# SSD stage: where the norm's sums live in PSUM, and in which groups the decays are formed

## What was changed

The norm's sum and its inverse root move from bank 5 (scores) to bank 6 (state product). The scores of step n+1 are issued ahead of y of step n instead of behind it, and no longer wait for the norm's multiply; the state product of the step after a norm waits for that multiply, and the sum waits for the state update. The double banks and the exponentials are split by group of four heads instead of by direction, each holding both directions side by side; GpSimd's add and VectorE's multiply run as two halves of 512 with semaphores of their own, for the halves 0 and 1. On VectorE the norm's multiply comes behind the gate's multiply instead of ahead of it.

```diff
--- before.py
+++ after.py
@@ -757,13 +757,13 @@
                            start=True, stop=True)
         mm.then_inc(*sig("s_dH", l, d, n))
 
-    def pe_s_L(pe, l, n, d, c):
-
-        for g in range(2):
-            o_ = pp[d][:, g * 512:(g + 1) * 512]
+    def pe_s_L(pe, l, n, g, c):
+
+        for d in range(2):
+            o_ = pp[g][:, d * 512:(d + 1) * 512]
             pe.matmul(o_, lhsT=RL2[0:102, c * 128:(c + 1) * 128], rhs=RF2[2 * d + g][0:102, :], start=True, stop=False)
             mm = pe.matmul(o_.rearrange("p (h t) -> p h t", h=4), lhsT=ident_b, rhs=mnegb[:, d * 128:(d + 1) * 128].unsqueeze(1).to_broadcast([128, 4, 128]), start=False, stop=True)
-        mm.then_inc(*sig("s_L", l, n, d))
+        mm.then_inc(*sig("s_L", l, n, g))
 
     def pe_s_W(pe, l, n, d, c):
 
@@ -800,10 +800,8 @@
         sq, _ = nsum[(l, i)]
         nt = s_norm_tiles(l)[i][1] * 128
         pe.wait_ge(*at("s_sq", l, i))
-        if i > 0:
-            pe.wait_ge(*at("s_fin", l, i - 1))
         for m in range(4):
-            mm = pe.matmul(ps[5][:, 256:256 + nt], lhsT=ones_b, rhs=sq[:, m, :], start=m == 0, stop=m == 3)
+            mm = pe.matmul(ps[6][:, 0:nt], lhsT=ones_b, rhs=sq[:, m, :], start=m == 0, stop=m == 3)
         mm.then_inc(*sig("s_sm", l, i))
 
     def s_order(l):
@@ -859,10 +857,12 @@
                 pe_s_L(pe, l, n + 1, 1, rev[n + 1])
                 if n > 0:
                     pe.wait_ge(*at("s_H", l, 1, n - 1))
+                if n - 4 in ends:
+                    pe.wait_ge(*at("s_fin", l, ends[n - 4]))
                 pe_s_dH(pe, l, 1, n, c, ps[6], 256, xwb)
-            pe.wait_ge(*at("s_PT", l, n))
-            if n - 3 in ends:
-                pe_s_sum(pe, l, ends[n - 3])
+            pe.wait_ge(*at("s_PT", l, n, 1))
+            if n + 1 < NB:
+                pe_s_S(pe, l, n + 1, rev[n + 1])
             pe.wait_ge(*at("s_Cw", l, n))
             if n > 0:
                 pe.wait_ge(*at("s_hc", l, n - 1))
@@ -870,13 +870,15 @@
                 pe.wait_ge(*at("s_u", l, n - 1))
             else:
                 pe.wait_ge(*at("s_hb", l, 0, NB - 2))
+            if n - 3 in ends:
+                if n + 1 < NB:
+                    pe.wait_ge(*at("s_H", l, 1, n))
+                pe_s_sum(pe, l, ends[n - 3])
             pe_s_y(pe, l, n, c)
-            if n + 1 < NB:
-                if n - 3 in ends:
-                    pe.wait_ge(*at("s_fin", l, ends[n - 3]))
-                pe_s_S(pe, l, n + 1, rev[n + 1])
         for n in (NB - 3, NB - 2, NB - 1):
             if n in ends:
+                if n - 2 in ends:
+                    pe.wait_ge(*at("s_fin", l, ends[n - 2]))
                 pe_s_sum(pe, l, ends[n])
 
     def keys_of(tb):
@@ -1360,8 +1362,9 @@
         if n - 2 >= s_order(l)[1]:
             dve.wait_ge(*at("s_y", l, n - 2))
         dve.wait_ge(*at("s_S", l, n))
-        dve.tensor_tensor(out=sPT[n % 2][:].rearrange("p (g h t) -> p g h t", g=2, h=4), in0=ps[5][:, 0:256].rearrange("p (g t) -> p g t", g=2).unsqueeze(2).to_broadcast([128, 2, 4, 128]),
-                          in1=sD[n % 2][0][:].rearrange("p (g h t) -> p g h t", g=2, h=4), op=ALU.mult)._wait_ge(*at("s_ds", l, n)).then_inc(*sig("s_PT", l, n))
+        for g in range(2):
+            dve.tensor_tensor(out=sPT[n % 2][:, g * 512:(g + 1) * 512].rearrange("p (h t) -> p h t", h=4), in0=ps[5][:, g * 128:(g + 1) * 128].unsqueeze(1).to_broadcast([128, 4, 128]),
+                              in1=sD[n % 2][g][:, 0:512].rearrange("p (h t) -> p h t", h=4), op=ALU.mult)._wait_ge(*at("s_ds", l, n, g)).then_inc(*sig("s_PT", l, n, g))
 
     def dve_s_u(dve, l, n, c):
         o_ = yT[:, 4:8, c * 128:(c + 1) * 128]
@@ -1373,7 +1376,7 @@
         dve.wait_ge(*at("s_rs", l, i))
         for m in range(4):
             o_ = yT[:, 4 + m, b0 * 128:(b0 + nb) * 128]
-            fin = dve.scalar_tensor_tensor(out=o_, in0=ps[5][:, 256:256 + nb * 128], scalar=convp[:, 28 + m:29 + m], in1=o_, op0=ALU.mult, op1=ALU.mult)
+            fin = dve.scalar_tensor_tensor(out=o_, in0=ps[6][:, 0:nb * 128], scalar=convp[:, 28 + m:29 + m], in1=o_, op0=ALU.mult, op1=ALU.mult)
         fin.then_inc(*sig("s_fin", l, i))
 
     def dve_ssd(dve, l):
@@ -1419,9 +1422,9 @@
             if n + 1 < NB:
                 dve_s_H(dve, l, 1, n, ps[6], 256)
                 dve_s_Cw(dve, l, n + 1, rev[n + 1])
+            dve_s_u(dve, l, n, c)
             if n - 3 in ends:
                 dve_s_fin(dve, l, ends[n - 3])
-            dve_s_u(dve, l, n, c)
             if n + 1 < NB:
                 dve_s_PT(dve, l, n + 1)
         for n in (NB - 3, NB - 2, NB - 1):
@@ -1740,10 +1743,10 @@
         s0, n = CTILES[ti][:2]
         act.activation(out=yT[:, 4 + m, s0:s0 + n], in_=ps[u % 5][:, 0:n], func=AF.Silu)._wait_ge(*at("s_ci", l, u)).then_inc(*sig("s_z", l, u))
 
-    def act_s_D(act, l, n, d):
+    def act_s_D(act, l, n, g):
         if n - 2 >= s_order(l)[1]:
-            act.wait_ge(*at("s_PT", l, n - 2))
-        act.activation(out=sD[n % 2][d][:], in_=pp[d][:, :], func=AF.Exp)._wait_ge(*at("s_L", l, n, d)).then_inc(*sig("s_de", l, n, d))
+            act.wait_ge(*at("s_PT", l, n - 2, g))
+        act.activation(out=sD[n % 2][g][:], in_=pp[g][:, :], func=AF.Exp)._wait_ge(*at("s_L", l, n, g)).then_inc(*sig("s_de", l, n, g))
 
     def act_s_W(act, l, n, d):
         if d == 0 and n - 1 >= s_order(l)[1]:
@@ -1768,8 +1771,8 @@
     def act_s_rs(act, l, i):
         nt = s_norm_tiles(l)[i][1] * 128
         rs = nsum[(l, i)][1]
-        act.activation(out=rs[:], in_=ps[5][:, 256:256 + nt], func=AF.Ln, bias=EPS, scale=1.0 / 512)._wait_ge(*at("s_sm", l, i)).then_inc(*sig("s_ln", l, i))
-        act.activation(out=ps[5][:, 256:256 + nt], in_=rs[:], func=AF.Exp, scale=-0.5)._wait_ge(*at("s_ln", l, i)).then_inc(*sig("s_rs", l, i))
+        act.activation(out=rs[:], in_=ps[6][:, 0:nt], func=AF.Ln, bias=EPS, scale=1.0 / 512)._wait_ge(*at("s_sm", l, i)).then_inc(*sig("s_ln", l, i))
+        act.activation(out=ps[6][:, 0:nt], in_=rs[:], func=AF.Exp, scale=-0.5)._wait_ge(*at("s_ln", l, i)).then_inc(*sig("s_rs", l, i))
 
     def act_ssd(act, l):
         rev, off, ends = s_order(l)
@@ -2017,8 +2020,9 @@
                            in1=decg[:, d, c, :].unsqueeze(2).to_broadcast([128, 4, 64]), op=ALU.mult)._wait_ge(*(at("s_hb", l, 0, n - 1) if d == 0 else at("s_hc", l, n - 1))).then_inc(*sig("s_hm", l, d, n))
 
     def pool_s_ds(pool, l, n):
-        pool.wait_ge(*at("s_de", l, n, 0))
-        pool.tensor_tensor(out=sD[n % 2][0][:], in0=sD[n % 2][0][:], in1=sD[n % 2][1][:], op=ALU.add)._wait_ge(*at("s_de", l, n, 1)).then_inc(*sig("s_ds", l, n))
+        for g in range(2):
+            t = sD[n % 2][g]
+            pool.tensor_tensor(out=t[:, 0:512], in0=t[:, 0:512], in1=t[:, 512:1024], op=ALU.add)._wait_ge(*at("s_de", l, n, g)).then_inc(*sig("s_ds", l, n, g))
 
     def pool_ssd(pool, l):
         rev, off, ends = s_order(l)
```

## What the kernel has to compute

```python
def ssd_chunk_scan(x, bm, cm, dt, a_head, state, with_outputs):
    la = dt * a_head
    def step(h, inp):
        acum = jnp.cumsum(lac, axis=-1)
        a_end = acum[..., -1]
        w = jnp.exp(a_end[..., None] - acum) * dtc
        h_new = jnp.exp(a_end)[..., None, None] * h + jnp.einsum('bhs,bhsp,bhsn->bhpn', w, xc, bc)
        seg = jnp.exp(jnp.where(tri, acum[..., :, None] - acum[..., None, :], -jnp.inf))
        scores = jnp.einsum('bhtn,bhsn->bhts', cc, bc) * seg * dtc[..., None, :]
        y = (jnp.einsum('bhts,bhsp->bhtp', scores, xc)
             + jnp.exp(acum)[..., None] * jnp.einsum('bhtn,bhpn->bhtp', cc, h))
        return h_new, y
...
    def finish(y, xs, p):
        y = (y + d_skip.astype(f32)[:, None] * xs).reshape(bsz, n, SSD_WIDTH)
        return rms_norm(y * jax.nn.silu(p['ssd_z'].astype(f32)), norm_g).astype(p['ssd_z'].dtype)
```

## Baseline

| | before |
|---|---|
| time, 3 runs, us | 2826.53, 3025.25, 3125.41 (median 3025.25) |
| profiled execution: its time, us | 2837.55 |
| profiled execution: span of the slowest core, us | 2836.0 |
| spans of the 8 cores, us | 2813.4 to 2836.0 |
| mean granted TensorE clock, median of die 0 and die 1 | 0.936, 0.932 |
| busy share PE, DVE, ACT, POOL | 84%, 57%, 45%, 22% |
| decays' sum L2021: executions, first and last start, us | 34, 526.2 to 2058.5 |

### Its profile

The page is one execution under the profiler, slowest core; times in us unless marked ns, Lnnn a source line. Parts: engine busy times, 40 slices in busy tenths (PEclk is TensorE's granted clock), DMA queues, the critical chain, the costliest instruction groups (busy, mean ns, idle before and its releaser), DMA issues.

```text
span 2836.0 us, 42287 instructions; the slowest of 8 cores (2813.4 to 2836.0 us)
## 1 busy us (share of the span) xinstructions
PE 2378.6 (84%) x14602; PEld 1211.4 (43%) x14602; DVE 1621.7 (57%) x2784; ACT 1265.8 (45%) x2306; POOL 633.6 (22%) x606
## 2 busy tenths in 40 slices
PE   3788868777678999999995977687776799999998
PEld 3434655434124445554442445453331144444444
DVE  1344877656733566566655437776575445666665
ACT  3554765565683521111135547645557824111112
POOL 1022542555600000000000323425564000000000
PEclk7778989888899999999997989898888999999999
DMA  9440950003305435543402203200033051221202
GB/s 200 165 59 13 93 46 1 9 1 46 45 1 148 54 58 86 74 57 49 61 30 92 37 12 24 16 1 8 1 45 45 1 150 29 45 45 30 45 16 119
DMA packets 167099, 145.76 MB, mean 51 GB/s; under 512 B 59052, under 2 KB 145196, under 8 KB 166640
## 3 DMA queue, kind: packets, MB, share of 16 engines
q0 software_dynamic: 140976, 83.56, 23.5%
q1 hardware_dynamic: 25920, 59.49, 6.2%
HBM read 200.37 MB, written 26.21 MB: 80 GB/s over the span
## 4 chain that ended last, share of the span: by engine, by line
PE 59%; DVE 11%; issue 11%; ACT 9%; POOL 5%; DMA 3%; DVEq 0%; POOLq 0%; ACTq 0%; SPq 0%
PE ps L1018 16%; PE ps L1005 15%; PE ps L987 6%; PE ps L736 4%; PE ps L485 4%; ACT X_PTa L1841 2%; PE ps L956 2%; POOL X_at L1948 2%; DMA Y_wm<-w_mod 1%; DVE Ym_mPT L1290 1%; PE ps L420 1%; DVE W_ntmp L1134 1%; PE ps L630 1%; DVE X_mh L1304 1%; ACT H_hT L1588 1%
## 5 line engine op out<-in xcount | busy, mean ns | idle before, releaser
L1018 PE MATMUL ps<-Y_hid,Y_yT 128*128 128x512 bf16 (+1 forms) x2304 | 494.4, 371 | 20.9 <-DVE X_xT L1525 20.9
L1868 ACT ACTIVATE Y_rl<-ps 128x512 f32<-128x512 f32 (+1 forms) x288 | 164.2, 573 | 716.8 <-PE ps L1005 704.4
L1005 PE MATMUL ps<-H_hT,Y_yT 128*128 128x512 bf16 (+1 forms) x2304 | 481.7, 367 | 2.3 <-DVE X_xT L1484 2.3
L1525 DVE SCALAR_TENSOR_TENSOR X_xT<-ps,C_modp,X_xT 128x512 f32<-128x512 f32 (+1 forms) x576 | 405.4, 720 | 70.6 <-PE ps L1018 34.3
L1507 DVE TENSOR_TENSOR Y_hid<-Y_rl 128x512 bf16<-128x512 f32 (+1 forms) x288 | 189.8, 663 | 316.0 <-ACT Y_rl L1868 315.4
L1018 PEld LDWEIGHTS ps<-Y_hid,Y_yT 128*128 128x128 bf16 x2304 | 225.7, 99 | 266.0 <-issue 30.5
L1005 PEld LDWEIGHTS ps<-H_hT,Y_yT 128*128 128x128 bf16 x2304 | 225.3, 98 | 247.1 <-issue 3.2
L987 PE MATMUL ps<-Y_yT,W_wo 128*128 128x512 bf16 (+1 forms) x864 | 182.7, 375 | 9.9 <-DVEq L396 9.7
L1841 ACT ACTIVATE X_PTa<-ps 128x1024 bf16<-128x1024 f32 x160 | 156.7, 1018 | 44.7 <-PE ps L947 25.4
L485 PE MATMUL ps<-H_hT,W_mw 128*128 128x512 bf16 (+1 forms) x640 | 147.7, 397 | 34.2 <-DVE W_graw L1173 27.5
L2102 POOL DMA_DIRECT2D Y_yT<-w_up x16 | 14.2, 887 | 635.3 <-PE ps L987 329.5
(11 more groups left out here) (278 smaller groups left out, 4257.5 us busy)
## 6 DMA issues: line engine op xcount, KB each, us to landing
xs_scratch<-X_xT SPq DMA_DIRECT2D x8, 2048.0 KB, 7.9
X_xT<-xs_scratch SPq DMA_DIRECT2D x8, 2048.0 KB, 21.2
Y_yT<-w_up POOLq DMA_DIRECT2D x16, 1024.0 KB, 9.9
Y_yT<-w_down POOLq DMA_DIRECT2D x32, 512.0 KB, 7.2
W_wm<-w_mod POOLq DMA_DIRECT2D x12, 1024.0 KB, 9.4
Y_xin<-x SPq DMA_DIRECT2D x16, 512.0 KB, 8.9
W_mw<-w_in POOLq DMA_DIRECT2D x8, 1024.0 KB, 15.3
out<-W_xo SPq DMA_DIRECT2D x16, 512.0 KB, 2.8
```

Source lines behind the costliest of these rows:

```text
L1005: mm = pe.matmul(ps[fc][:, 0:n], lhsT=wu[sl % 2][:, k, fc * 128:(fc + 1) * 128], rhs=hT[:, k, s0:s0 + n], start=k == 0, stop=k == 7)
L1018: mm = pe.matmul(ps[4 + i % 3][:, 0:n], lhsT=wd[sl % 2][:, 4 * (c // 4) + fc, (c % 4) * 128:(c % 4 + 1) * 128], rhs=hid[s % 2][:, fc, 0:n] ...
L1525: dve.scalar_tensor_tensor(out=xT[:, c, s0:s0 + n], in0=ps[4 + i % 3][:, 0:n], scalar=modp[l][:, 40 + c, j:j + 1], in1=xT[:, c, s0:s0 + n] ...
L1868: act.activation(out=rl[fc % 2][:, 0:n], in_=ps[fc][:, 0:n], func=AF.Relu)._wait_ge(*at("f_up", l, s, fc)).then_inc(*sig("f_rl", l, s, fc))
```

## Timing with the edit

The kernel now needs 0.94% less time.

| | before | after |
|---|---|---|
| time, three executions each, us | 2825.68, 2826.28, 2826.53 | 2798.01, 2799.71, 2800.79 |
| ratio, 95% interval | | 0.9906 [0.9887, 0.9925] |
| profiled execution: span of the slowest core, us | 2836.0 | 2796.5 |
| spans of the 8 cores, us | 2813.4 to 2836.0 | 2781.6 to 2796.5 |
| mean granted TensorE clock, median of the dies | 0.936, 0.932 | 0.942, 0.943 |

Of five timings of each kernel two were disturbed by a lower clock on one die or both and are left out (3094 and 2926 us after, 3125 and 3025 us before). The change gains 0.94%, that is 26.6 of 2826.5 us; I had forecast 45.

The account below looks back on a forecast made before the run. The prediction took a ring of waits through all four engines as the bound: 3.5 us saved in each of 13 pairs, 45 us, counting 3 us for other steps as possibly lost again, from about 2831 to 2786 us, range 2748 to 2826.

Parts of the forecast that it names:

- The ring of waits as the bound: In the loop: no engine but a ring of waits through all four sets the time, 16.0 us for two steps.
- the sum's first term: In each pair of steps, one with a norm: the scores' wait for the norm's multiply goes, 3.2 us.
- The forecast saving of 3.5 us a pair: Per pair of steps: 3.2 for the wait and some 1.5 for the add, less about 1.2, out of 16.0 us.
- The saving of 1.5 us a pair from adding the decays in halves: GpSimd's decays' add of 3.10 us ahead of the product is halved, the first half early: some 1.5 us a pair.
- The 1.2 us a pair that were to come back through the place of the norm's multiply on VectorE: On VectorE the norm's multiply now stands ahead of the next state product, which waits for it: about 1.2 us lost a pair.
- The number of pairs, 13: Pairs of steps that gain 3.5 us each: 6 to 7 in each layer, 13 in all, 45 us.
- The steps without a norm, 3 us: Loop steps without a norm gain little, 3 us, which the closing norms may cost again.
- The rival, that each pair grows by the norm's multiply of 1.66 us: VectorE becomes the ring's longest part: 22 us more over 13 pairs, to 2853 us; no chance of its own given.

## Afterwards

### Why the prediction was right in direction and range, and too large in size

**The cause of the gain.** TensorE no longer waits for the norm's multiply before it forms the next scores. Before, this wait stood in 13 pairs of steps (41.0 us in all, about 3.2 each) with everything that TensorE had queued behind. With only the norm's sums moved to the state product's bank, and the waits that this needs, the kernel took 2805.5 to 2806.0 us, a ratio of 0.9929 [0.9910, 0.9948], and a pair of steps 13.8 us instead of 15.6: 20 of the 26.6 us. The decays in halves add most of the rest; alone they gave 2806.2 and 2807.0 us.

**The ring of waits as the bound: right.** The forecast was that no engine's work but a ring of waits through all four sets the time of the loop. The work of the engines is the same but for the second halves, and the loop's pairs fell from 15.6 to 13.4 us. The pairs and the two tails add up to 26.7 us.

**The step that failed: the size of the sum's first term.** I let the wait of 3.2 us go in full. With the bank move alone a pair lost 1.8 us. In place of the old wait TensorE got a new one: ScalarE holds its second edge and decay exponentials until the norm's sums have come (1.90 us idle), then does the state copy and the squares as well, and TensorE waits 1.79 us for the next edges. I had seen that ScalarE would still sit idle and gave it no price. Behind that gap the granted clock went on falling to 1.2 GHz, as it did before behind the old wait: of the changed kernel's 88 pairs 74 ran at a mean granted clock of 0.87 and took 13.48 us, 8 ran at 1.00 and took 12.06. With twelve unused matmuls in the gap 86 of 88 pairs ran at 1.00 and took 12.1 us, that is 3.5 us below the kernel before. The forecast saving of 3.5 us a pair is thus what the change gives at an unbroken full clock; at the clock that it really got, it was 2.2 to 2.3. That the number comes out as 3.5 is partly luck: the forecast had no price for the clock, and at a granted clock of 1.00 its terms of 3.2 for the wait, 1.5 for the add and 1.2 lost again came out as 2.4, 1.1 and nothing (pairs of 13.17 us with the bank move and of 12.06 with the halves too, after 15.6 before, where no pair ran at 1.00).

The page "TensorE: Matmul & The Clock Gate" of the Trainium skill, section "HAM oscillation — how this bites in real kernels", says that waits between bursts of matmuls can send the array back to its half clock again and again, so that the work after each wait starts at the lower clock. This trace agrees: 0.61 us for the matmul behind the gap at 613.66 us, and 0.39 us for the same one a pair earlier. The waits described there are for DMAs and longer than the 1.79 us seen here.

**The saving of 1.5 us a pair from adding the decays in halves: nearly right alone, mostly unseen on top of the bank move.** Alone it measured 1.2 to 1.4 us a pair. With the bank moved, 0.1 to 0.4 us were left. The clock hides part of it: with the add in one piece the pairs at a granted clock of 1.00 took 13.17 us, with the halves 12.06, but only 8 of 88 pairs ran there, against 23 of 88 with the add in one piece. Most of what the halves still gave lies ahead of each layer's first norm: from the first decays' matmul to the first norm's multiply the two layers together took 3.6 us more than before with the add in one piece and 4.9 us less with the halves. The forecast had put 3 us on all steps without a norm.

**The 1.2 us a pair that were to come back through the place of the norm's multiply on VectorE: not seen, and without a ground.** The multiply stands ahead of the next step's product before the change as well; only the gate's multiply now goes ahead of it. With that order and the scores early, a pair took 13.5 to 13.7 us, against 13.8 to 13.9 with both in their old places. VectorE had the room: 8.5 us of work in 13.6.

**The number of pairs, 13: right as a count of waits, but the last one of each layer stands in another ring.** In the tail of the last three norms the gain was 0.84 and 1.11 us, not 3.5. 2 x 2.5 = 5 us of the forecast went there.

**The steps without a norm, 3 us: of that order.** From a layer's first decays' matmul to its first norm's multiply the kernel needs 2.2 us less in layer 0 and 2.7 less in layer 1. The closing norms cost nothing again.

**The rival, that each pair grows by the norm's multiply of 1.66 us because the state product now waits for it: did not occur.** That wait has no entry in the list of waits after the change: the multiply was always done in time, and the chain runs over ScalarE and TensorE.

**The range** (2748 to 2826 us) held 2800.8 us. The time missed by less than the gain did, 15 against 18 us, as the forecast started from 2831 us and the kernel before takes 2826.

### What to carry to other kernels

When a wait is taken out of a ring through several engines, walk the whole ring again with the new order and price the next wait, above all where an engine's own list puts a late result (here the norm's sums) ahead of work that is ready: moving two ScalarE functions behind two others gave 36 us more, after a change on four engines had given 26. Two savings on one ring need not add up: here 1.8 and 1.3 us a pair alone made 2.2 to 2.3 together, and 3.5 once the gap was filled. And look at the granted clock stretch by stretch: a gap on TensorE costs its own length and then the slower matmuls behind it, so a change that shortens a gap without closing it can leave that second cost in place; the same pairs at both clocks in one trace give its price.

### What the runs showed of the hardware that I had not expected

Behind gaps of 1.79 us the granted clock fell from 2.4 to 1.2 GHz for some 3 us, and 80 of the changed kernel's 88 pairs had such a fall. It did not fall behind each such gap: in the changed kernel, core 5, the gap that ended at 601.61 us was followed by full clock, the gap of the same length that ended at 613.66 us by half. With that gap at 0.49 us (twelve extra matmuls), or with 0.86 us as the longest, nearly all pairs stayed at full clock (86 and 88 of 88). No run separates the length of the gap from the share of the pair in which TensorE works, which both runs raised. By stretches of 1 us on core 5 of the changed kernel (length, busy time of PE, PEld, DVE, ACT and POOL with counts, granted clock, DMA share, GB/s):

```profile
612.00:613.00 1.00, 0.00 (x0) 0.00 (x0) 1.00 (x4) 1.00 (x2) 1.00 (x2) 1.00 0.00 0
613.00:614.00 1.00, 0.34 (x2) 0.14 (x2) 1.00 (x4) 1.00 (x3) 1.00 (x2) 0.95 0.00 0
614.00:615.00 1.00, 1.00 (x5) 0.42 (x4) 1.00 (x2) 0.91 (x2) 0.87 (x2) 0.50 0.00 0
615.00:616.00 1.00, 1.00 (x5) 0.14 (x3) 0.03 (x1) 0.04 (x1) 0.77 (x1) 0.50 0.00 0
616.00:617.00 1.00, 1.00 (x10) 0.80 (x9) 0.61 (x2) 1.00 (x2) 0.00 (x0) 0.50 0.00 0
617.00:618.00 1.00, 1.00 (x19) 0.90 (x18) 0.95 (x1) 0.70 (x2) 0.94 (x1) 0.85 0.00 0
```

Unused matmuls thus made the loop faster: a pair with 98 matmul records took 12.0 us, a pair with 84 of them 13.6.

GpSimd's add took 1.26 to 2.26 us for the same 128x512 elements, and 2.34 to 3.33 us for 128x1024, within one core's two loops. No run here looked for the reason.
